# Residual loads on GpSimd, PSUM banks taken one by one, and a weight's lower part inside a norm

### What does this kernel compute?

```python
h = h + o @ w_out[l]                                  # block 1; h is the input x here
m = rmsnorm(h, norm_mlp[l]) @ w_up[l]
h = h + jnp.square(jax.nn.relu(m)) @ w_down[l]
...
ret = head_group_norm(chunkwise_retention(q, k, v), ret_gn_g)     # block 2, 8 heads
ret = (jax.nn.silu(g.astype(jnp.float32)) * ret).astype(h.dtype)
h = h + jnp.concatenate([ret, lru], axis=-1) @ w_out
h = h + memory_cross_attention(rms_norm(h, xattn_norm_g), rms_norm(mem, mem_norm_g), w_xq, w_xk, w_xv, w_xo)
h = h + peer_ffn(rms_norm(h, ffn_norm_g), peer_w_q, peer_sub_keys, peer_u, peer_v)
```

### What was edited?

The four loads of `hT` move from ScalarE's stream to GpSimd's, behind the same wait on `half_spent`. In `three`, each bank is asked for before its first matmul, no longer all three at the start. In the norm of the seventh retention head (`h == 6`), VectorE makes the next weight half's lower part between the mean and the reciprocal, and leaves it out at its old place. In the eighth head, ScalarE runs a square root on one column behind the sigmoid, whose result nothing reads.

```diff
             def three(hi, lo, where, gate, last):
-                b = [bank_of() for c in range(3)]
+                b = []
                 first = half.n
                 def some(part, ks):
                     for c, k8 in ks:
                         j, k = first + 3 * part + c, 8 * part + k8
+                        if k == 0:
+                            b.append(bank_of())
                         if k8 == 0:
@@ ScalarE, recurrences
                     act(sg, g2[:, h, :], ACT.Sigmoid).then_inc(silu_in, 1)
+                    if h == 7:
+                        act(stat[0][:, 0:1], ones[:, 0:1], ACT.Sqrt)
                     yield
@@ ScalarE, main
             weave(mixers(), projections(), 1.6)
-            on.wait_ge(half_spent, SPENT["mem"])
-            for q in range(4):
-                sc.dma_start(hT[:, 4 * q:4 * q + 4, :], A["xT"][:, 4 * q:4 * q + 4, :]).then_inc(h_back[q], 16)
@@ VectorE
-            def root_of(name, bank, width, count, eps):
+            def root_of(name, bank, width, count, eps, between=None):
                 ...
                 ve.tensor_scalar(r, bank[:, 0:width], 1.0 / count, eps, ALU.mult, ALU.add).then_inc(mean, 1)
+                if between:
+                    between()
                 on.wait_ge(rooted, i + 1)
                 ve.reciprocal(r, r).then_inc(v_seq, seq.one())
...
+            ahead = Count()
+            def lower_ahead():
+                lower()
+                ahead.one()
             def next_half():
-                if half.n:
+                if ahead.n:
+                    ahead.n = 0
+                elif half.n:
                     lower()
                 half.one()
...
-                    r = root_of(f"ret{h}", banks[7], T, 128, 1e-5)
+                    r = root_of(f"ret{h}", banks[7], T, 128, 1e-5, lower_ahead if h == 6 else None)
@@ GpSimd
                 gp.tensor_tensor(m1l[:, k, :], memT[:, k, :], m1h[:, k, :], ALU.subtract).then_inc(xl_p, 1)
+            on.wait_ge(half_spent, SPENT["mem"])
+            for q in range(4):
+                gp.dma_start(hT[:, 4 * q:4 * q + 4, :], A["xT"][:, 4 * q:4 * q + 4, :]).then_inc(h_back[q], 16)
             for stage in ("mlp", "mix", "xattn", "ffn"):
                 sum_squares(stage)
```

### What did one profiled run look like?

The page is one execution under the profiler, slowest core; times in us unless marked ns, Lnnn a source line. Parts: engine busy times, 40 slices in busy tenths (PEclk is TensorE's granted clock), DMA queues, the critical chain, the costliest instruction groups (busy, mean ns, idle before and its releaser), DMA issues.

```text
span 3304.7 us, 43323 instructions
## 1 busy us (share of the span) xinstructions
PE 3030.5 (92%) x17852; PEld 2369.6 (72%) x17852; DVE 1929.5 (58%) x2900; ACT 1282.4 (39%) x2364; POOL 360.7 (11%) x368
## 2 busy tenths in 40 slices
PE   8999999999999999999999999889888877777777
PEld 8889879999999999989989997444444333232332
DVE  6567665555555555676765454555555655555554
ACT  4555554444434345565544342222222222222222
POOL 1000000000000001100000012222212222222221
PEclk9999999999999999999999999999999989999999
DMA  7554446555555555544455448999999999999998
GB/s 216 191 198 150 157 141 221 186 180 182 188 179 182 188 179 195 194 166 153 153 180 203 141 154 362 431 430 430 431 430 431 430 425 431 431 431 431 431 431 361
DMA packets 94832, 910.78 MB, mean 276 GB/s; under 512 B 10464, under 2 KB 14952, under 8 KB 19756
## 3 DMA queue, kind: packets, MB, share of 16 engines
q0 software_dynamic: 38320, 541.61, 38.5%
q1 hardware_dynamic: 48672, 344.41, 30.0%
q10 hardware_dynamic: 7644, 21.99, 2.2%
HBM read 898.53 MB, written 9.45 MB: 275 GB/s over the span
## 4 chain that ended last, share of the span: by engine, by line
PE 66%; DMA 22%; DVE 7%; ACT 4%; issue 1%; ACTq 0%; POOL 0%; DVEq 0%; POOLq 0%
PE sums L561 15%; PE sums L563 15%; PE sums L562 15%; DMA area<-in_uv,cst 12%; PE sums L1042 9%; DMA ringx<-in_uv,cst 8%; DMA ring<-in_uv,cst 2%; PE sums L999 2%; DVE area L2337 2%; PE sums L623 1%; DVE wl L1725 1%; PE sums L625 1%; PE sums L624 1%; ACT cst L1088 1%; DVE ringx L2337 1%
## 5 line engine op out<-in xcount | busy, mean ns | idle before, releaser
L1725 DVE TENSOR_TENSOR wl<-ring,wh 128x1024 fp32r<-128x1024 f32 x612 | 749.9, 1230 | 583.8 <-ACT wh L1088 582.3
L1088 ACT ACTIVATE wh<-ring 128x1024 fp32r<-128x1024 f32 x612 | 643.5, 1054 | 456.3 <-PE sums L563 401.3
L1088 ACT ACTIVATE cst<-cst 128x1 f32<-128x1 f32 (+2 forms) x787 | 234.8, 299 | 913.6 <-DVE cst L2337 852.2
L1042 PE MATMUL sums<-area,cst 128*128 128x512 f32 x1032 | 477.2, 609 | 96.4 <-ACT cst L1088 96.3
L2337 DVE CUSTOM_DVE_ANT_0 area<-area 128x2048 f32<-128x2048 f32 x129 | 295.6, 2292 | 269.4 <-DMA area<-in_uv,cst 269.4
L1042 PEld LDWEIGHTS sums<-area,cst 128*128 128x128 f32 x1032 | 192.4, 193 | 360.7 <-issue 198.5
L561 PE MATMUL sums<-normed,wh 128*128 128x256 f32 x1440 | 407.2, 283 | 1.2 <-DVE wl L1725 1.2
L563 PE MATMUL sums<-normed,wl 128*128 128x256 f32 x1440 | 406.7, 282 | 0.0
L1042 PE MATMUL sums<-ringx,cst 128*128 128x512 f32 x680 | 323.8, 622 | 90.0 <-ACT cst L1088 90.0
L1042 PEld LDWEIGHTS sums<-ringx,cst 128*128 128x128 f32 x680 | 128.8, 196 | 272.7 <-ACT cst L1088 138.3
L2337 DVE CUSTOM_DVE_ANT_0 ringx<-ringx,area 128x2048 f32<-128x2048 f32 x86 | 197.1, 2291 | 184.5 <-DMA ringx<-in_uv,cst 184.5
(11 more groups left out here) (361 smaller groups left out, 5597.1 us busy)
## 6 DMA issues: line engine op xcount, KB each, us to landing
ring<-in_w_in_a SPq DMA_DIRECT2D x66, 1024.0 KB, 4.9
ring<-in_w_up SPq DMA_DIRECT2D x64, 1024.0 KB, 4.9
ring<-in_w_down SPq DMA_DIRECT2D x64, 1024.0 KB, 4.9
ring<-in_w_out SPq DMA_DIRECT2D x32, 1024.0 KB, 5.0
ring<-in_w_in_b SPq DMA_DIRECT2D x16, 1024.0 KB, 4.9
ring<-in_w_xk SPq DMA_DIRECT2D x16, 1024.0 KB, 5.3
ring<-in_w_xv SPq DMA_DIRECT2D x16, 1024.0 KB, 5.1
ring<-in_w_xq SPq DMA_DIRECT2D x16, 1024.0 KB, 5.0
```

Of the source, the lines that this page charges most:

```text
L1042: mm = te.matmul(sums[t][:, 512 * i:512 * i + 512], diag[:, n % 2, :], v[:, 512 * i:512 * i + 512], start=False, stop=n % 128 == 127)
L1088: return sc.activation(out, in_, f, **kw)
L1725: ve.tensor_tensor(wl[:, j % 3, :], ring[:, load % 3, j % 2 * 1024:j % 2 * 1024 + 1024], wh[:, j % 3, :], ALU.subtract).then_inc(lo_in, 1)
```

### What were the times without the change?

| | |
|---|---|
| measured, median of 3 runs | 3311.97 us (3306.01 to 3312.02) |
| profiled execution: time, span | 3307.08 us, 3304.7 us |
| TensorE busy | 3030.5 us (92%) |
| VectorE busy | 1929.5 us (58%) |
| ScalarE busy | 1282.4 us (39%) |
| GpSimd busy | 360.7 us (11%) |
| granted TensorE clock, mean | 0.989 |

### What was predicted before the run?

TensorE was taken to bound the kernel up to the expert stage, with the gather-bound second half keeping its length. The terms 1.2 + 2.0 + 0.7 = 3.9 us took 3312.0 to 3308.0 us, range 3302 to 3313.

### Faster or slower?

Change in run time: -0.18%.

The changed kernel takes 3303.17 us (median of 16 runs, 3300.60 to 3304.09), the kernel before, run beside it, 3309.45 us (16 runs, 3305.98 to 3312.35). The ratio is 0.9982, interval 0.9975 to 0.9989: 6.3 us or 0.2% less. The runs of before fall into two groups, eight from 3305.98 to 3307.38 and eight from 3311.52 to 3312.35; those of after form one. So 3309.45 us is the middle of the empty gap between two groups.

What follows compares the result with a forecast made beforehand.

Steps and rivals of the forecast that it cites:

- the gain of the residual's loads: First output product: loads on GpSimd remove the 1.9 us wait, but the first sum awaits the landing; counted 1.2 us.
- that at the retention heads: Last retention projection: the 2.6 us wait goes, the last head's rotation waits some 0.6 us; the chain keeps 2.0 us.
- the fourth wait that the prediction named: TensorE's wait of 2.3 us for the last head's lower part; named among the waits, without a term in the sum.
- the change can give back only the waits that it touches: TensorE up to the expert stage: matmuls run almost without a gap, so only the few touched waits can be gained.
- The banks did what was said: three() asks for the late third bank only at use: its first half starts at once, 2.6 and 0.7 us waits go.
- The reciprocal was to start 2.2 us later: Seventh head's norm: behind the lower part of 1.22 us the reciprocal starts near 1672.2, at 1670.02 before.
- The eviction was to come 1 us later: Last retention projection: its eviction comes about 1 us later; 1.13 us of the lower part's old VectorE place is saved.
- The rotation was to wait 0.6 us: Last (eighth) retention head: its rotation waits some 0.6 us because the eviction comes about 1 us later.
- The outcome that it feared: Last head's chain delayed by 2.2 us, residual some 5 us later stalling first evictions: 3319 us; slower given 0.05.
- it brings little: Early Sqrt in the eighth head: little gain, as its table load already hid under a lower part; no size given.

### Why was the prediction right, and where it fell short?

**Outcome.** 3303.17 us lies in the range, 3302 to 3313, and the way was right, but the forecast was 3.9 us faster and the medians differ by 6.3 us. The main cause of the gain is that TensorE no longer stands idle at three places. The first output product no longer waits 1.9 us for a weight's lower part, since ScalarE no longer issues the residual's loads ahead of it. The output product of the second block no longer waits 2.6 us for the last eviction of the retention projections, since it asks for each bank only at its first use. For the same reason the product after cross attention no longer waits 0.7 us. In the first trace of before and the trace after, both at full clock there, the stretches around these places are shorter by 1.76 + 1.47 + 0.91 = 4.1 us.

That the forecast of 3.9 us comes so near to these 4.1 us is partly luck: the gain of the residual's loads was put 0.5 us too low and that at the retention heads 0.5 us too high. The measured difference is loose as well, since its interval, 0.9975 to 0.9989, is a gain of 3.6 to 8.3 us and takes in 3.9 us. The sum has no term for the fourth wait that the prediction named, 2.3 us for the lower part of the eighth head's result; the wait stayed. And 3312.0 less 3.9 is 3308.1 us, not 3308.0 us.

**The step that failed: a wait was counted at its own length.** The prediction said that the change can give back only the waits that it touches. What it left out is that the granted clock of TensorE can be low for a while behind a wait, so that more than the wait is lost, and more is won where it goes. In the first trace of before it was 1.00 behind each of these waits. Two of three further executions of the same kernel had 0.57 and 0.60 behind the 1.9 us wait, and two had 0.50 to 0.82 in windows behind the 2.6 us wait. These windows are means over part of a time at TensorE's lower level, 1.2 of 2.4 GHz. Such a fall cost 1.5 us behind the first wait and 1.5 to 2.8 us behind the second, read from the lengths of the stretches around them. The Trainium skill, "TensorE: Matmul & The Clock Gate", section "What's actually happening", says that a gate sets the array to half or full rate by how busy it has lately been; the traces agree on the half rate, with 0.50 granted in one and matmuls of 0.41 us in place of 0.28 us in another, each behind an idle time. Why the same wait brings a fall in one execution and none in another, the runs do not show.

With the waits gone the falls behind them are gone: with the residual's loads on GpSimd the stretch of the trace around the first output product took 23.37 to 23.46 us in all five traces, with them on ScalarE 24.93 to 25.14 us in three traces, at full clock, and 26.62 to 26.96 us in three others, where the clock fell. The means of all traces bring the sum near the measured one. The first stretch falls from 25.88 us (the six) to 23.41 us (the five). The one from the seventh head's norm to the eighth's last lower part falls from 26.12 us (five traces with the banks and norms of before) to 23.48 us (the one trace of the change). From there to the last head of cross attention it falls from 204.07 us (the same five) to 203.02 us (five with the banks changed). That is 2.5 + 2.6 + 1.1 = 6.2 us against 6.3 us. About 0.1 us of it is neither a wait nor the clock: more traces of the one set than of the other have the output products at 5.65 us each in place of 5.60 us. This is an estimate from few traces, and its nearness to 6.3 us is luck in part, as the median of before itself moved by 2.5 us between sets of runs. But the places are shown: outside these stretches no two traces differ by more than 1.3 us ahead of the first and 0.4 us behind the last.

**The residual's gain was put too low.** The prediction gave the loads' move to GpSimd 1.2 of the 1.9 us, because the first sum would wait for the landing. It did wait, 2.44 us, but VectorE had the next lower parts done by then, and TensorE did not wait. The stretch around that product fell by 1.76 us, and by 1.73 us with the loads moved and nothing else changed. That kernel took 3306.41 us beside 3307.59 us of before (ratio 0.9994, interval 0.9985 to 1.0003), so the stretch shows the gain and the time alone does not.

**The banks did what was said.** Asking for each PSUM bank only at its first use, and nothing else, made the kernel 3.4 us faster (ratio 0.9987, interval 0.9978 to 0.9996), with 2.80 us at the retention heads, as the first half of the product had its weights ready and its bank free.

**The lower part inside the norm: the steps held, but its price was put too low.** The reciprocal was to start 2.2 us later; it starts 2.99 us behind the mean in place of 0.90 us, 2.1 us later. The eviction was to come 1 us later; it comes 5.64 us behind the mean in place of 4.68 us. The rotation was to wait 0.6 us; it waits 0.5 us. What was missed is that the next lower part, right behind the late eviction, also holds back the rotation's first step on VectorE (from 0.73 us behind the rotation's start to 0.99 us). With that lower part put back at its old place and the rest kept, the stretch from the seventh head's mean to the eighth's last lower part is 0.95 us shorter (22.53 us in place of 23.48 us), where the prediction had 0.6 us. With the square root's cost, below, the whole change keeps 1.47 us of the 2.80 us of the banks; the prediction had 2.0 of 2.6 us. The outcome that it feared, 3319 us by a reciprocal that delays the chain by its whole 2.2 us and a residual that stalls the first evictions, did not come: the later reciprocal moved the eviction by 0.96 us, and TensorE did not wait for the residual.

**The early square root costs 0.40 us; the prediction said that it brings little.** Without it the same stretch took 23.08 us. It was right that the table load at its old place hid under a lower part: before, it ran from 1688.80 to 1690.08 us, and VectorE made a lower part and the mean from 1688.82 us on, which the next square root waited for until 1690.41 us. At the new place its 1.28 us stand in front of an upper part on ScalarE. VectorE waits 0.44 us for that and makes the lower part ahead of the eighth head's masked scores, so the head's chain waits. The Trainium skill, "ScalarE: Activation LUTs", section "What ACT_TABLE_LOAD costs", gives about 1283 ns for a load; the row has 1.28 us. The Trainium skill adds there, in the same section, a drain that makes a switch about 2.66 us; here the measured switch is shorter, 1.31 us from the end of the activation before (1674.51 us) to the start of the next (1675.82 us). What counted was which instruction stands behind the load. With both parts out of the heads and the rest kept the kernel took 3301.77 us beside 3307.59 us of before.

**The starting point.** The forecast subtracted from 3312.0 us, the median of three runs, two of which were of the upper group. Sixteen runs gave 3309.45 us, in the middle of a gap from 3307.38 to 3311.52 us that none of them fell into. Two later sets of runs of the same kernel, 33 and 19, gave 3307.59 and 3306.97 us, and 19 of the 33 lie in that gap. So the 6.3 us depend on how many of the sixteen fell into the upper group.

### What carries over to other kernels?

Where TensorE is the bound, count a wait of it at more than its length: look at the granted clock and the duration of the matmuls behind it, in more than one trace, before the runs of a kernel are called noisy. Ask for a buffer where it is first written, not where the code that will use it begins. Moving work into an idle slot of one engine is worth nothing by itself: read which instruction of that engine stands next in order, as both moves in the retention heads delayed the chain of the eighth head, which the output product waits for.

### What did the runs show of the hardware?

The granted clock fell behind waits of 1.9, 2.3 and 2.6 us in some executions and not in others of the same program. In four traces of the kernel before, it fell behind waits of 1.88 and 1.92 us at the first output product, and stayed at 1.00 behind waits of 1.88 and 1.73 us. Behind the wait of 2.59 us, the same in all four, it fell in two. With the banks changed the wait of 2.3 us remains, and the clock fell behind that one in two of five traces: without the early square root (0.83 from 1690 to 1700 us), and without the lower part inside the norm (0.87). Each time the stretch through cross attention was 0.4 us longer than in a trace at full clock whose products came at the same rate (202.87 us against 202.49 us, and 203.50 us against 203.12 us). Runs of before spread over 8 us, those of the changed kernel over 3.5 us. That such falls make these spreads is inferred from the few traces, and what decides between the executions was not tried.

ScalarE's four issues of the residual took 2.89 to 3.48 us in six traces, where its two issues ahead of them took 0.33 us each in the first; GpSimd's four took 2.18 or 2.19 us in five traces.

Between the retention heads and cross attention, the products of 128 columns each of the second block's output projection follow each other every 5.60 us in three traces (the first of before, after, after without the square root) and every 5.65 us in the eight others, the three later ones of the kernel before among them, at a granted clock of 1.00. That is 0.6 us over eleven products. The same kernel has both, so the program alone does not decide it, and what sets it stays open.
